# A decoder layer in fp32 on one core: another order of work at two turns between stages

### What is the reference?

```python
h = x + W_out[rms(yA); rms(yB)]          # yA: gMLP gate; yB: window attention, 8 heads, sinks, relative bias
h = h + MemoryCrossAttn(rms(h), mem)     # 4 heads over 256 memory tokens
h = h + PEER(rms(h))                     # 16384 experts of one neuron, 8 heads, top 16
y = rms_final(h)

def swa_sample(q, k_new, v_new, k_buf, v_buf, rel_bias, sink):
    kk = concatenate([k_buf, k_new], axis=1); vv = concatenate([v_buf, v_new], axis=1)
    o = attend_sink(qh, kk, vv, rel_bias_logits(d, rel_bias), mask, sink)

def memory_kv(mem, g_src, w_mk, w_mv):
    mn = rms_norm(mem, g_src)
    return (mn @ w_mk), (mn @ w_mv)      # for both 128-row tiles of memory

def memory_attn(x, g, w_mq, w_mo, mk, mv):
    q = rms_norm(x, g) @ w_mq
    return x + softmax(q k / sqrt(128)) v @ w_mo

# PEER as dense products: out += (gate * gelu(x @ U.T)) @ V, gate is 0 for what is not selected
```

### Which lines change?

In stage A's last turn the sample bias is made behind the transposes of tile 7, the projection of tile 7 is cut up (`last_projected`: 4 matmuls ahead of the scores, 12 between them), and the products of memory tile 0 go ahead of the wait for the exponentials. `m_turn` has memory tile 1 ahead of the sample's projection. The memory tiles' transposes use banks 0 and 1, their products banks 2, 3 and 6, 7. The query weights `wmq` lie at another place in SBUF and are loaded as soon as the sample's exponentials are transposed. In stage B the first tile's probabilities are transposed behind the next tile's queries. At the turn to the output stage two tiles of `acc` are loaded ahead of the last hidden block's store, and in the first quad VectorE adds each part of the sums ahead of an expert and not behind it.

```diff
@@ -106,13 +106,15 @@
     ktile = sb("ktile", [128, KV])
     z = sb("z", [128, 2 * MIXC])
     qT = sb("qT", [128, 4, 128])
+    yA = sb("yA", [128, 2 * MIXC])
+    wsTs = sb("wsTs", [128, GRP, 128])
+    at_wmq = (cursor[0] + 31) // 32 * 32
     sc = sb("sc", [128, NH, 2 * WIN])
+    lnrow = sb("lnrow", [128, 2, MIXC])
+    kTc_s = sb("kTc_s", [128, DEC_B, WIN])
     PT = sb("PT", [128, NH, 2, 128])
-    yA = sb("yA", [128, 2 * MIXC])
     yT = sb("yT", [128, DC, 128])
...
@@ -155,6 +156,8 @@
     at_mkTc = cursor[0]
     mkTc_s = sb("mkTc_s", [128, DEC_B, MH, NMEM])
     mvc_s = sb("mvc_s", [128, DEC_B, 2, MW])
+    assert cursor[0] <= at_wmq
+    cursor[0] = at_wmq
     wmq = sb("wmq", [128, DC, MW])
...
@@ -344,6 +347,14 @@
             c = slice(half_ * 512, half_ * 512 + 512)
             mm_sum(ps[0:pp, 2 + half_, :], [(yT[:, dc, 0:pp], wout[:, dc, c]) for dc in range(DC)], "a_out")
 
+    def last_projected(m):
+
+        half_, dc = m // DC, m % DC
+        i = nc.tensor.matmul(ps[:, 2 + half_, :], yT[:, dc, :], wout[:, dc, half_ * 512:half_ * 512 + 512],
+                             start=(dc == 0), stop=(dc == DC - 1))
+        if dc == DC - 1:
+            i.then_inc(sem("a_out"), 1)
+
     def a_pe(e, t, n):
         p = width(t)
         if t is not None and not (isinstance(t, int) and t == 0):
@@ -352,13 +363,17 @@
         last = isinstance(t, int) and t == LAST
         first = isinstance(t, int) and t == 0
         if last:
-            projected(e, t)
+            s_bias_pe(e)
         if t is not None:
 
             e.wait_ge(sem("a_kT"), t + 1)
             e.wait_ge(sem("a_q"), t + 1)
             need(e, "a_o_ready", t)
             if last:
+                e.wait_ge(sem("a_yT"), t * 2)
+                for m in range(4):
+                    last_projected(m)
+                e.wait_ge(sem("s_bias"), 8)
...
-                i.then_inc(sem("s_st"), 1)
+                        if kvh == NKV - 1 and b == DEC_B - 1:
+                            i.then_inc(sem("s_st"), 1)
+                        if kvh * DEC_B + b < 12:
+                            last_projected(4 + kvh * DEC_B + b)
...
@@ -379,6 +397,8 @@
                                             ident[0:DEC_L, 0:DEC_L])
                     if h % 2:
                         i.then_inc(sem("a_s"), 1)
+                m_transposes(e, 0)
+                m_products(e, 0)
...
+            if last:
+                e.wait_ge(sem("m_xT"), 2)
...
+            if sample:
+                e.wait_ge(sem("a_rstd"), NT + 1)
+                m_square(e, 0)
             e.wait_ge(sem("a_stat"), t + 1)
...
             if sample:
-                e.wait_ge(sem("a_rstd"), NT + 1)
-                m_square(e, 0)
+                m_square(e, 1)
                 e.wait_ge(sem("s_ot"), 1)
                 nc.scalar.activation(oTs[:], ps[0:HD, 6, :], ACT.Copy).then_inc(sem("s_ot_sb"), 1)
+                m_act(e, 0)
...
+        if sample:
+            s_bias_dve(e)
...
+        if sample:
+            e.wait_ge(sem("a_tx"), NT + 1)
+            m_scaled(e, 0)
...
                 nc.vector.tensor_tensor(at(xres, t - 1)[0:pp, c], at(xres, t - 1)[0:pp, c], ps[0:pp, 2 + k, :],
                                         ALU.add).then_inc(sem("a_xmid"), 1)
+        if sample:
+            m_gained(e, 0)
...
-                e.wait_ge(sem("a_tx"), NT + 1)
-                m_scaled(e, 0)
+                m_scaled(e, 1)
...
-        m_transposes(e, 0)
-        m_products(e, 0)
-        e.wait_ge(sem("a_y_ready"), NT + 1)
-        pe_transposes(yA, banks(0, 2), SAMPLE, "a_yt")
         m_transposes(e, 1)
         m_keys(e, 0)
+        m_products(e, 1)
+        e.wait_ge(sem("a_y_ready"), NT + 1)
+        e.wait_ge(sem("m_xT"), 4)
+        pe_transposes(yA, banks(0, 2), SAMPLE, "a_yt")
+        m_keys(e, 1)
         e.wait_ge(sem("a_yT"), (NT + 1) * 2)
         for k in range(2):
             c = slice(k * 512, k * 512 + 512)
             e.wait_ge(sem("m_kv"), k + 1)
             mm_sum(ps[0:SAMPLE, 2 + k, :], [(yT[:, dc, 0:SAMPLE], wout[:, dc, c]) for dc in range(DC)], "a_out")
-        m_products(e, 1)
 
     def m_turn_dve(e):
         e.wait_ge(sem("a_yt"), NT + 1)
         e.wait_ge(sem("a_out"), NT * 2)
         for k in range(2):
             gained(yT, banks(0, 2), 1, SAMPLE, k * 4, 4).then_inc(sem("a_yT"), 1)
-        m_scaled(e, 1)
-        m_gained(e, 1)
+        b_scaled(e, 0)
...
-            e.wait_ge(sem("s_ot_sb"), 1)
+            e.wait_ge(sem("a_yT"), NT * 2)
         else:
             e.wait_ge(sem("m_xT"), 2)
-        pe_transposes(xn, banks(6, 2), 128, "m_tx")
+            e.wait_ge(sem("a_yA"), NT + 1)
+        pe_transposes(xn, banks(0, 2), 128, "m_tx")
...
-            e.wait_ge(sem("m_kT"), 1)
+            e.wait_ge(sem("s_ot_sb"), 1)
         for k, w in enumerate((wmk, wmv)):
-            mm_sum(ps[:, 2 + 2 * m + k, :], [(xT[:, dc, :], w[:, dc, :]) for dc in range(DC)], "m_mm")
...
         return [(real(i - 2), real(i - 1), real(i), real(i - 4)) for i in range(NT + 3)]
+
+    def probabilities(e, t, p):
+        e.wait_ge(sem("b_p"), t + 1)
+        need(e, "b_xmid", t * 2)
+        for h in range(MH):
+            for mh in range(2):
+                i = nc.tensor.transpose(ps[:, 6 + h // 2, (h % 2) * 256 + mh * 128:(h % 2) * 256 + mh * 128 + p],
+                                        Pm[0:p, h, mh * 128:(mh + 1) * 128], ident[0:p, 0:p])
+        i.then_inc(sem("b_pt"), 1)
 
...
+        if t is not None and t > 0:
+            probabilities(e, t, p)
         if q is not None:
...
             if c is not None:
                 e.wait_ge(sem("c_xf"), c + 1)
             pe_transposes(xn, banks(0, 2), width(ORD[x]), "b_tx")
-            if x == 0:
-                m_keys(e, 1)
+        if t == 0:
+            probabilities(e, t, p)
...
@@ -1539,9 +1576,12 @@
         cuts = (0, 4, 9, 13, OGRP)
         for qd in range(NQUAD - 1):
             for j in range(QUAD):
-                expert(e, (qd + 1) * QUAD + j)
+                if qd > 0:
+                    expert(e, (qd + 1) * QUAD + j)
                 for k in range(cuts[j], cuts[j + 1]):
                     summed(e, qd, k)
+                if qd == 0:
+                    expert(e, QUAD + j)
...
 
-            m_square(act, 1)
-            m_act(act, 0)
             m_keys_act(act, 0)
             act.wait_ge(sem("m_rstd"), 2)
+            act.drain()
...
             sp.wait_ge(sem("kv_out"), 64)
+            sp.wait_ge(sem("a_vln"), NT + 1)
+            sp.wait_ge(sem("a_pt"), (NT + 1) * 4)
+            load(wmq[:], w_mq, "w_in_2")
             sp.wait_ge(sem("a_xmid"), (NT + 1) * 2)
             sp.wait_ge(sem("m_xn"), 2)
-            load(wmq[:], w_mq, "w_in_2")
             load(mkTc_s[:], mkTc, "s_k_in")
             load(wmo[:], w_mo, "w_out_in")
             load(mvc_s[:], mvc, "s_in")
...
                     block_in(g + 2)
+                if g == NB - 1:
+                    sp.wait_ge(sem("u_lo"), NB)
+                    load(acc[0:SAMPLE, slot(NT), :], x3_d[SEQ:T, :], "acc_in_0")
+                    acc_in(0, 1, 0)
                 if g >= NQB:
                     sp.wait_ge(sem("gelu"), (g + 1) * NG)
                     load(hid_d[g - NQB], hid[:, g % 2, :], f"hid_out_{g % 2}")
```

More of the change, by code:

```diff
@@ L108, in hymba_step_kernel @@
     qT = sb("qT", [128, 4, 128])
+    yA = sb("yA", [128, 2 * MIXC])
+    wsTs = sb("wsTs", [128, GRP, 128])
+    at_wmq = (cursor[0] + 31) // 32 * 32
     sc = sb("sc", [128, NH, 2 * WIN])
+    lnrow = sb("lnrow", [128, 2, MIXC])
+    kTc_s = sb("kTc_s", [128, DEC_B, WIN])
     PT = sb("PT", [128, NH, 2, 128])
-    yA = sb("yA", [128, 2 * MIXC])
     yT = sb("yT", [128, DC, 128])
     vln = sb("vln", [128, MIXC])
-    lnrow = sb("lnrow", [128, 2, MIXC])
-    wsTs = sb("wsTs", [128, GRP, 128])
     wsSs = sb("wsSs", [SAMPLE, GRP, SAMPLE])
@@ L127, in hymba_step_kernel @@
     hank = sc
-    kTc_s = sb("kTc_s", [128, DEC_B, WIN])
     cursor[0] = ab
@@ L582, in a_pool @@
             m_pool(e, ch, 0)
+            m_pool(e, ch, 1)
         if t is not None:
@@ L709, in a_dve @@
         if sample:
-            m_gained(e, 0)
+            m_gained(e, 1)
         if t is not None:
@@ L787, in s_bias_pe @@
         i.then_inc(sem("s_bias_mm"), 1)
-        e.wait_ge(sem("s_bias"), 8)
     def s_bias_dve(e):
@@ L818, in m_products @@
         else:
-            e.wait_ge(sem("m_kT"), 1)
+            e.wait_ge(sem("s_ot_sb"), 1)
         for k, w in enumerate((wmk, wmv)):
-            mm_sum(ps[:, 2 + 2 * m + k, :], [(xT[:, dc, :], w[:, dc, :]) for dc in range(DC)], "m_mm")
+            mm_sum(ps[:, 2 + 4 * m + k, :], [(xT[:, dc, :], w[:, dc, :]) for dc in range(DC)], "m_mm")
     def m_keys(e, m):
@@ L825, in m_keys @@
         if m == 0:
+            e.wait_ge(sem("a_ptV"), NT + 1)
+        else:
             e.wait_ge(sem("a_o_ready"), NT + 1)
         for h in range(MH):
```

(14 more changed lines are left out.)

### What does the profiler show before the change?

How to read it: one execution, slowest core, us unless ns; L and a number is a source line. 1 busy time by engine, 2 the same in 40 slices (tenths; PEclk the granted TensorE clock), 3 DMA queues, 4 the chain that set the end, 5 groups by cost and what they waited for, 6 DMA issues and landing times.

```text
span 4215.2 us, 56180 instructions
## 1 busy us (share of the span) xinstructions
PE 4146.2 (98%) x22038; PEld 3640.9 (86%) x22038; DVE 2401.5 (57%) x4596; ACT 1284.7 (30%) x2696; POOL 412.0 (10%) x262
## 2 busy tenths in 40 slices
PE   8999899999999999999999999899999999999999
PEld 5666567899999999999999999888888888888887
DVE  2333114313999866788887882355555555555554
ACT  2222112211222225666666663211111111111111
POOL 0000000111222121111111111000000000000000
PEclk9999799999999999999999999999999999999999
DMA  5000131111222223433343445655555555555552
GB/s 192 0 0 0 59 135 33 50 41 43 92 93 90 86 93 123 156 144 137 152 162 154 159 162 169 191 133 146 134 140 135 145 135 140 140 140 140 140 140 74
DMA packets 386592, 484.85 MB, mean 115 GB/s; under 512 B 290720, under 2 KB 308648, under 8 KB 383208
## 3 DMA queue, kind: packets, MB, share of 16 engines
q1 hardware_dynamic: 383976, 411.43, 32.5%
q10 hardware_dynamic: 2448, 71.30, 4.0%
HBM read 329.78 MB, written 153.89 MB: 115 GB/s over the span
## 4 chain that ended last, share of the span: by engine, by line
PE 97%; DMA 1%; DVE 1%; ACT 1%; issue 0%; SPq 0%; ACTq 0%; POOL 0%; DVEq 0%; POOLq 0%
PE ps L334 47%; PE ps L1154 41%; PE ps L1192 3%; PE ps L1170 1%; PE ps L328 1%; DMA xres<-x 1%; PE ps L389 0%; DMA gate_in<-gates 0%; PE ps L929 0%; PE ps L947 0%; PE ps L415 0%; PE ps L467 0%; PE ps L922 0%; PE ps L942 0%; DMA toeplitz_rows<-PT 0%; PE ps L465 0%
## 5 line engine op out<-in xcount | busy, mean ns | idle before, releaser
L1154 PE MATMUL ps<-xh,uh 128*128 128x364 f32 (+1 forms) x3456 | 1137.6, 329 | 1.1 <-ACT uh L1230 1.1
L1154 PE MATMUL ps<-xl,uh 128*128 128x364 f32 (+1 forms) x3456 | 1136.4, 329 | 0.0
L1154 PE MATMUL ps<-xh,ul 128*128 128x364 f32 (+1 forms) x3456 | 1135.3, 329 | 0.0
L1518 DVE TENSOR_TENSOR acc<-acc,ps 128x512 f32<-128x512 f32 x576 | 391.7, 685 | 647.3 <-PE ps L334 647.3
L334 PE MATMUL ps<-vh,w 128*128 128x512 f32 x2176 | 680.4, 389 | 0.0
L1154 PEld LDWEIGHTS ps<-xh,uh 128*128 128x128 f32 x3456 | 650.4, 188 | 4.5 <-issue 3.0
L1154 PEld LDWEIGHTS ps<-xl,uh 128*128 128x128 f32 x3456 | 650.2, 188 | 0.2 <-issue 0.2
L1154 PEld LDWEIGHTS ps<-xh,ul 128*128 128x128 f32 x3456 | 649.5, 188 | 0.0
L1312 POOL TENSOR_TENSOR ul<-ur,uh 128x1024 fp32r<-128x1024 f32 x144 | 354.6, 2463 | 1523.5 <-ACT uh L1230 1523.5
L334 PEld LDWEIGHTS ps<-vh,w 128*128 128x128 f32 x2176 | 408.3, 188 | 85.6 <-issue 0.8
L334 PE MATMUL ps<-vl,w 128*128 128x512 f32 x1152 | 448.1, 389 | 0.0
(11 more groups left out here) (237 smaller groups left out, 4699.9 us busy)
## 6 DMA issues: line engine op xcount, KB each, us to landing
hidden_after_gelu<-hid SPq DMA_DIRECT2D x128, 544.0 KB, 3.0
gates<-gs ACTq DMA_DIRECT2D x17, 4096.0 KB, 11.3
act_in<-hidden_after_gelu SPq DMA_DIRECT2D x128, 544.0 KB, 5.8
gate_in<-gates SPq DMA_DIRECT2D x128, 544.0 KB, 7.3
ur<-u_t SPq DMA_DIRECT2D x128, 512.0 KB, 4.4
vr<-v_w SPq DMA_DIRECT2D x128, 512.0 KB, 3.5
ur<-wq SPq DMA_DIRECT2D x16, 512.0 KB, 4.2
win<-w_in SPq DMA_DIRECT2D x2, 2048.0 KB, 13.6
```

Source lines behind the costliest of these rows:

```text
L1154: i = nc.tensor.matmul(ps[:, h_bank(like, k), 0:w], lhsT, rhs, start=(m == 0), stop=(m == len(parts) - 1))
L1518: nc.vector.tensor_tensor(acc[:, slot(t), c], acc[:, slot(t), c], ps[:, k % O_BANKS, :], ALU.add).then_inc(sem("added"), 1)
```

### How long did it take before?

| what | value |
|---|---|
| time, median of 3 runs | 4212.82 us (4212.35 to 4214.74) |
| the profiled execution's own time | 4217.02 us, its span 4215.2 us |
| TensorE (PE) busy | 4146.2 us, 98% of the span |
| VectorE (DVE), ScalarE (ACT) busy | 2401.5 us (57%), 1284.7 us (30%) |
| share of PE in the chain that ended last | 97% (L334 47%, L1154 41%) |
| the sample bias matmuls (L784) start, and the projection behind them | 435.51 us, 443.67 us |
| granted TensorE clock, 430 to 475 us and 475 to 525 us | 0.72 and 0.64 |
| granted TensorE clock, 575 to 600 us and 600 to 625 us | 0.70 and 1.00 |
| granted TensorE clock, 2676 to 2710 us and 2710 to 2760 us | 0.89 and 0.97 |
| DMA share of its 16 engines, 2676 to 2710 us | 0.81 |

### Did it help?

Run time went down by 0.76%.

The changed kernel takes 4181.14 us (median; runs from 4176.97 to 4184.90) against 4213.05 us before (4212.35 to 4214.74): ratio 0.9924, 95% interval 0.9910 to 0.9937, 32 us faster. The profiled execution of before was a slow one for its kernel (4217.02 us) and that of after the fastest (4176.97 us), so the two traces lie 40 us apart; the traces tell where the time went, the medians how much it was.

A forecast was written before the change was run, and what follows sets the result against it. TensorE was taken to bound the kernel in the changed stretches. Gains of 13, 11 and 7 us sum to 31, less some 2 us for lost clock: 4212.8 - 29 = 4184 us, range 4175 to 4195.

The forecast's parts named there:

- the turn from stage A to the memory stage: From the prompt's last tile to the sample's memory stage: fewer TensorE waits and less lost to low clock, about 13 us.
- the memory stage's start: At the first memory tile's probabilities: next tile's queries fill the Pm wait and run at higher clock, about 11 us.
- the turn to the output stage: Around experts 4 and 7: adds ahead of expert 4 remove nearly all of an 11.8 us wait, net 7 us.
- clock lost around a new wait: Around the wait for expert 7 ahead of the second quad: some 2 us taken off the 31 us sum.
- The forecast's own two terms: Memory stage's start: 5.4 us for the filled Pm wait, 6.2 us for 64 query matmuls if the clock stays up.
- the new wait that was foreseen: Ahead of the output stage's second quad: expert 7 comes behind the last add, a wait of about 4.6 us.
- The clock term: Turn from stage A: scores between the projection's matmuls, so scores and later dense groups lose less to low clock, 3 to 8 us.
- The 13.7 us that the forecast took for a dense group at full clock: Turn from stage A: the full-clock time set against the projection's 17.06 us, and used for four dense groups there.
- The wait for the exponentials: Turn from stage A: of TensorE's 5.8 us wait, 3 to 4 us saved, as normalisation waits for the same VectorE work.
- The step that said that memory tile 0's products fill the wait for the exponentials: Turn from stage A: the first memory tile's transposes and products go ahead of that wait, 3 to 4 us saved.
- The step that gave the scores a higher clock by their alternation with dense matmuls: Turn from stage A: scores between the projection's matmuls lose less to low clock, as do later dense groups, 3 to 8 us.
- The way to a slower kernel: Turn from stage A: alternation keeps the clock low, four dense groups take twice as long, about 48 us; slower: chance 0.02.

### Why was the prediction right, and where a step was off?

The forecast was 4184 us, 29 us less than before, by three gains: 13 us in the turn from stage A to the memory stage, 11 us at the memory stage's start, 7 us at the turn to the output stage, less 2 us for clock lost around a new wait. The kernel took 4181.14 us against 4213.05. By medians of kernels with a part undone the gains are 9.6, 14.0 and 7.35 us. That the total came so close is in part luck: the first gain was forecast 3.4 us too large and the second 3.0 us too small.

**The main cause is that TensorE stands idle less at three places, and that its clock stays up where it used to fall behind a wait.** In the traces, over the four stretches in which the kernels differ, TensorE's idle time fell from 40.6 to 22.2 us, and its busy time for the same instructions from 376.5 to 354.1 us as the granted clock rose (0.74 to 0.88 at the turn from stage A, 0.73 to 1.00 at the memory stage's start, 0.92 to 1.00 in the output stage's first quad, which sums the first four blocks of experts). TensorE is busy for 98% of the span and bounds everything behind these places, and the three gains add up to 31 of the 32 us measured, so each reaches the end undiminished.

**The memory stage's start was right in kind, and a little small (11 us forecast, 12.9 us in the pair of traces, 14.0 us by medians).** The first tile's probabilities made TensorE wait 5.4 us, and behind that wait the next tile's 64 query instructions took 13.55 us where they take 7.09 us at full clock. The forecast's own two terms, 5.4 and 6.2 us, add up to 11.6. The term that was missed: the transposes (two groups, 1.97 against 0.89 and 1.71 against 0.88 us) and the PV products (probabilities times values, 3.08 against 2.02 us) next to them are slowed too; a wait of 0.9 us that comes in takes part of that back. That it is the idle time that lowers the clock is shown by filling it: with the probabilities put back ahead of the queries and seven 128x512 products that nobody reads in the wait, the queries took 7.09 us and the kernel 4185.43 us, against 4195.09 us and 13.55 us without those products. In the kernel before with only this part and the turn to the output stage changed, that stretch of 32.7 us fell to 19.8 us as well, so it does not lean on the new stage A. The Trainium skill, "TensorE: Matmul & The Clock Gate", section "What's actually happening", says that "the default state is throttled, and activity releases the throttle"; this trace agrees, 0.50 behind the wait and 1.00 where it was filled.

**The turn to the output stage came out close to the forecast (7 us, or 5 us with the lost clock taken off; measured 7.35 us).** Expert 4's gates land late, so the adds ahead of it free the PSUM banks and the 11.8 us wait goes; expert 7 now stands behind the last add, and TensorE waits 4.6 us for it ahead of the second quad, the new wait that was foreseen. In the traces the second quad starts 52.0 us and not 60.6 us behind the first, 7.2 us of it by less waiting and 1.4 us by the higher clock of the first quad, which the forecast did not count. Of the 2 us that it took off for the clock behind the new wait, 1.7 us were lost: the second quad's first 70 instructions took 17.7 us where 70 at the pace of the first quad (47.45 us for 208) take 16.0. With this part alone undone the kernel took 4188.49 us, with a wait of 11.7 us again.

**The turn from stage A was right in direction and too large (13 us forecast, 9.6 us by medians; one pair of traces shows 16.8 us), and two of its reasons did not hold.** The forecast had about 7 us of waits and 3 to 8 us of clock. The sum of the waits is right: TensorE's idle time in the stretch fell from 15.4 us to between 8.35 and 8.75 us in all six traces of kernels with this part. The clock term is the one that was too large: if 6.7 of the 9.6 us are waits, about 3 us are left for the clock, the low end of the range (an estimate, as it takes a trace and medians together). It also varies from run to run: the same instructions were busy 101.5 to 104.4 us in two traces with the old order and 94.3 to 97.3 us in four with the new. The 13.7 us that the forecast took for a dense group at full clock stands in none of its rows; such groups took 13.95 us.

- The wait for the exponentials, of which the forecast counted 3 to 4 us as saved, gave only about 1.3: TensorE's 5.8 us there became 3.1 us for the scaled memory tile 0 and 1.4 us for its transposes to be copied. Two other things made up for it: a wait of 1.5 us for memory tile 1 went, which the forecast did not count, and the wait ahead of the sample bias (0.9 us) went with those for the bias and yT (1.6 and 1.4 us).
- The step that said that memory tile 0's products fill the wait for the exponentials failed. With those products behind the attention of the sample, TensorE's idle time was 8.35 us against 8.75 us, the wait for the exponentials 0.7 us, and the kernel took 4182.06 us, the same within the runs' spread. The transposes of memory tile 0, moved ahead, and the wait for its scaling take that room already.
- The step that gave the scores a higher clock by their alternation with dense matmuls is right about the clock and wrong about its worth. The scores stayed at 0.49 us a pair, but each dense matmul between them took 1.05 us where one in a full-speed group takes 0.87: projection and scores took 24.1 us in all. With the projection in one piece ahead of the scores these fell to the low clock and the two took 27.5 us, of which 3.0 us came from a low clock at the projection's start, ahead of any score; without those it is 24.5 us. That kernel took 4181.15 us, the same as the changed one's.

What remains for this part is what both of these kernels keep. The sample bias is made behind the transposes of tile 7, in the time of the yT products, so that the projection starts 6.3 us earlier (443.67 to 437.40 us); the forecast had 3.8 us from waits, and 2.2 us more came as transposes and bias matmuls took 3.0 us and not 5.2. Memory tile 0 is scaled and transposed ahead of the exponentials, and memory tile 1 goes ahead of the sample's projection. Which of these is worth what was not tried.

**The way to a slower kernel did not come.** It was that small matmuls between dense ones hold the clock down. In the trace the alternating stretch, 435 to 462 us, had a granted clock of 1.00. Its price was also added up wrongly: four dense groups of 13.7 us at twice their time cost 55 us by its own figures, and not 48.

**What stays open** is why the changed kernel's runs spread over 8 us. The new wait ahead of the second quad is not enough to explain it: the kernel with the filled wait has it too, and its runs lie within 1.8 us. Traces of four kernels with the same stage A differ there by up to 2.85 us (103.06 and 103.03 us in two, 105.68 and 105.88 us in two), nearly all of it TensorE's busy time; the second memory tile's products took 14.00 us in one and 16.56 us in another. The Trainium skill, "TensorE: Matmul & The Clock Gate", section "What's actually happening", says that the number of matmuls that run at the low clock changes from run to run of one kernel; these four traces fit that.

### What carries over to other kernels?

Price a wait of a TensorE-bound kernel by the wait and by the clock behind it: compare the same instructions behind the wait and elsewhere in the trace (13.55 against 7.09 us here), and move work with its operands ready into the gap. Where a queue of an engine has a late load ahead of work that frees buffers, put the freeing work first, and look at once at what now comes last. Judge a reordering by the medians of kernels with a part undone; a pair of traces overstated this one by 8 us, and of two plausible reasons within it one took no wait away and the other cost as much as it gave.

### What did the hardware show that was not expected?

A low clock can last through almost 20 us of unbroken busy time. With the first tile's probabilities transposed ahead of the next tile's queries again, these were the wait and the stretches behind it (start and end, length, then busy us and instructions of TensorE, of its weight loads, of VectorE, ScalarE and GpSimd, granted clock, DMA share, GB/s):

```profile
549.00:554.00 5.00, 0.00 (x0) 0.00 (x0) 2.48 (x4) 3.08 (x10) 0.27 (x1) 1.00 1.09 469
554.00:572.00 18.00, 17.64 (x83) 17.65 (x84) 1.38 (x3) 0.98 (x2) 0.90 (x2) 0.50 0.69 264
...
554.36:574.20 19.84, 19.84 (x94) 19.84 (x95) 2.64 (x4) 0.98 (x2) 0.55 (x1) 0.50 0.63 239
574.80:575.50 0.70, 0.70 (x5) 0.46 (x5) 0.66 (x1) 0.00 (x0) 0.00 (x0) 1.00 0.00 0
```

TensorE stood idle for 5 us and then was busy for 19.84 us without a break with transposes and 128x128 fp32 products, at 0.50 (1.2 GHz) all the way. The clock rose just behind 574.20 us, still among the last 128x128 products (they end at 574.81), and the scores behind them (64 instructions) took 13.96 us, the same as at full clock. In the changed kernel the first group of products with 512 columns also began at 0.50, behind memory tile 0's transposes, and took 16.2 us where a whole group at full clock takes 13.95. The Trainium skill, "TensorE: Matmul & The Clock Gate", section "Why this matters for your kernels", advises keeping TensorE busy without a break to reach full clock; here the measurement decides, and being busy alone did not do it in these 19.84 us.

Extra work that nobody reads can shorten a kernel: with 6.0 us of it in that 5.4 us wait the kernel took 4185.43 us, and 4195.09 us without.
